# Hybrid decoder layer with 32 experts: reordered router, another selection of the top four, split waits around the experts

### What does this kernel compute?

```python
def hybrid_layer(h, mem, ...):                       # h: 256 tokens x 1024, float32
    p = rms_norm(h, norm_mix_g) @ w_in
    h = h + concatenate([nsa_mixer(p...), rwkv7_mixer(p...)]) @ w_out
    h = h + memory_cross_attention(rms_norm(h, norm_x_g), rms_norm(mem, norm_mem_g), ...)
    h = h + moe_ffn(rms_norm(h, norm_ffn_g), router_w, router_b, mlp1_w, mlp1_b, mlp2_w, mlp2_b)
    return h

def moe_ffn(x, ...):
    logits = x @ router_w + router_b                 # 32 experts
    top_v, top_i = lax.top_k(logits, 4)
    gate = jax.nn.softmax(top_v)
    # each expert e on the tokens that chose it, then the weighted sum over a token's four experts:
    #   clamped_swiglu(x @ mlp1_w[e] + mlp1_b[e]) @ mlp2_w[e] + mlp2_b[e]
```

### What was edited?

Eleven matmuls of constants are put at the start of TensorE's program, and five ahead of its wait for the chosen experts; nobody reads their result. The router multiplies the residual hT instead of the gained copy hnT, with the gain put into the router's weights. The sum of squares after the cross-attention is made in two parts, ahead of the logits' transposition, and the second half of the row transposes comes behind it. The top four are found by replacing the four largest logits of a row and comparing with the row before (`match_replace`, `not_equal`). The places need two matmuls instead of three, count from 1, and the gates are computed behind `choose(0)`. The gather signals its two halves apart; the first item starts after the first half's slots and two of its four bias products. In the last item the scatter of the item before and the first turn of the activation come earlier, and the end signals each half row apart.

```diff
+LEAST = -3e38
...
-        lw, le, key, pick = (view(kf, 64 * i, TT, NE) for i in range(4))
-        chosen, place = view(kf, 256, TT, NE), view(kf, 320, TT, NE)
+        lw, left = (view(kf, 72 * i, TT, NE + 8 - TOPK) for i in range(2))
+        le = view(kf, 192, TT, NE)
+        chosen = view(kf, 256, TT, NE)
...
+            def keep_busy(times):
+
+                for _ in range(times):
+                    pe.matmul(psum[:, 7, 0:P], ones[:, :], ones[:, :], start=True, stop=True)
+
             xsum = tile("xss", freed=("rms_ready", 1))
             t = tile("job", J_LORA, freed=("lora_taken", 1))
             pe.wait_ge(sem("eps_set"), 1)
+            keep_busy(11)
...
-            def summed(which, n):
-
-                pe.wait_ge(sem("squares_added"), 4 * n + 4)
-                t = tile("ss", which, freed=("token_rs", 5 * n + 1))
+            def summed(which):
+
+                pe.wait_ge(sem("squares_added"), 4)
+                t = tile("ss", which, freed=("token_rs", 1))
                 for tt in range(TT):
                     for c in range(2):
                         mm = pe.matmul(t[:, NE * tt:NE * tt + NE], sqs[:, c, tt * P:(tt + 1) * P], ones[:, 0:NE],
                                        start=c == 0, stop=c == 1)
                 mm.then_inc(sem("tile_ready"), 1)
+
+            def crossed_sum(last):
+
+                pe.wait_ge(sem("part_squares" if last else "squares_added"), 8)
+                if not last:
+                    tile("ss", "crossed", freed=("token_rs", 6))
+                t = psum[:, tiles["ss", "crossed"][0], :]
+                for tt in range(TT):
+                    for c in range(2 if last else 1):
+                        part = sq[1][:, c] if last else sqs[:, 0]
+                        mm = pe.matmul(t[:, NE * tt:NE * tt + NE], part[:, tt * P:(tt + 1) * P], ones[:, 0:NE],
+                                       start=not last and tt == 0, stop=last and c == 1, skip_group_check=True)
+                if last:
+                    mm.then_inc(sem("tile_ready"), 1)
...
-                pe.wait_ge(sem("hn_scaled"), j + 5)
+                pe.wait_ge(sem("h_added"), j + 5)
                 for k in (2 * j, 2 * j + 1):
                     r = slice(NE * (k % 4), NE * (k % 4) + NE)
-                    mm = pe.matmul(logits[r, 0:T], rw[:, k, :], hnT[:, k, :], start=k < 4, stop=k >= 4,
+                    mm = pe.matmul(logits[r, 0:T], rw[:, k, :], hT[:, k, :], start=k < 4, stop=k >= 4,
...
             turn_rows(0)
+            crossed_sum(False)
             router_step(3)
-            turn_rows(1)
+            crossed_sum(True)
             pe.wait_ge(sem("logits_T"), 1)
             t = tile("logits", freed=("chosen", 1))
             for tt in range(TT):
                 mm = pe.matmul(t[:, tt * NE:(tt + 1) * NE], logT[:, tt * P:(tt + 1) * P], ident32[:, :],
                                start=True, stop=True)
             mm.then_inc(sem("tile_ready"), 1)
-            summed("crossed", 1)
-
+            turn_rows(1)
+
+            keep_busy(5)
             pe.wait_ge(sem("chosen"), 1)
             t = tile("places", freed=("places", 1))
-            pe.matmul(t[:, 0:NE], before[:, :], chosen[:, 0, :], start=True, stop=True)
-            pe.matmul(t[:, NE:2 * NE], ones[:, :], chosen[:, 0, :], start=True, stop=False)
-            pe.matmul(t[:, NE:2 * NE], before[:, :], chosen[:, 1, :], start=False, stop=True) \
+            pe.matmul(t[:, 0:2 * NE], before[:, :], chosen[:, :, :], start=True, stop=False, skip_group_check=True)
+            pe.matmul(t[:, NE:2 * NE], ones[:, :], chosen[:, 0, :], start=False, stop=True, skip_group_check=True) \
               .then_inc(sem("tile_ready"), 1)
             t = tile("counts", freed=("places", 2), bank=6)
             pe.matmul(t[:, 0:NE], ones[:, :], chosen[:, 0, :], start=True, stop=False)
                     for tt in range(TT):
                         mm = pe.matmul(psum[:, 4 + k // 4, k % 4 * PAIR:(k % 4 + 1) * PAIR], h[:, tt, k * P:(k + 1) * P],
                                        sel[:, tt, :], start=tt == 0, stop=tt == 1)
-                mm.then_inc(sem("gathered"), 1)
+                    if k % 4 == 3:
+                        mm.then_inc(sem("gathered"), 1)
...
+                    if stage == 0 and n == 0 and k == 4:
+                        pe.wait_ge(sem("slots_in"), 2)
...
+                        if last and par and n and k == 3:
+                            turn_act(i, 0)
...
+            def turn_act(i, n):
+
+                pe.wait_ge(sem("swiglu"), i * 2 + 2 + n)
+                pe.wait_ge(sem("act_out"), i * 2 + 1 + n)
+                for m in (2 * n, 2 * n + 1):
+                    mm = pe.transpose(psum[:, 6, m * P:(m + 1) * P], actv[:, m * P:(m + 1) * P], ident[:, :])
+                mm.then_inc(sem("act_turned"), 1)
+
+            def second(i, n, sides, stage):
+
+                pe.wait_ge(sem("act_out"), i * 2 + 2 + n)
+                for q in sides:
+                    for m in range(2):
+                        at = 16384 + 4096 * n + 2048 * q + 1024 * m
+                        if at % PIECE == 0:
+                            landed(i, at // PIECE, stage)
+                        for o2 in range(2):
+                            mm = pe.matmul(psum[64 * o2:64 * o2 + 64, 7, :],
+                                           actT[:, 2 * n + m, 64 * q:64 * q + 64],
+                                           ring[:, at + 512 * o2:at + 512 * o2 + 512],
+                                           start=at == 16384, stop=at == 24576 - 1024)
+                        if (at + 1024) % PIECE == 0:
+                            mm.then_inc(sem("piece_used"), 1)
 
             def item(j, par, stage, ahead=None, last=False):
                 i = j * 2 + par
                 first = stage == 0
-                pe.wait_ge(sem("slots_in"), j * 2 + 2)
+                pe.wait_ge(sem("slots_in"), 1 if first else j * 2 + 2)
                 pe.wait_ge(sem("hot"), i + 1)
                 pe.wait_ge(sem("swiglu"), i * 2 + 1)
-                for g in range(4):
-                    n, half, r = g // 2, g % 2, slice(NE * g, NE * g + NE)
-                    pe.matmul(psum[64 * half:64 * half + 64, 4 + n, :], hot[r, :], bias1[r, :], start=True, stop=False)
-                hidden(i, par, 0, stage, ahead)
+                for g in range(2 if first else 4):
+                    hidden_bias(g)
+                hidden(i, par, 0, stage, ahead, last)
                 pe.wait_ge(sem("gated"), i + 1)
                 pe.wait_ge(sem("y_out"), i + 1)
                 for tt in range(TT):
                     mm = pe.transpose(psum[:, 7, tt * P:(tt + 1) * P], selg[:, tt, :], ident[:, :])
                 mm.then_inc(sem("gated_turned"), 1)
+                if last and par:
+                    scatter(1 - par)
                 if first:
                     pe.wait_ge(sem("gate_spread"), 1)
                     for tt in range(TT):
                         mm = pe.transpose(psum[:, 6, tt * P:(tt + 1) * P],
                                           gate4[:, tt, :, :].rearrange("p a b -> p (a b)"), ident[:, :])
                     mm.then_inc(sem("gate_turned"), 1)
-                hidden(i, par, 1, stage, ahead)
+                if first:
+                    for g in range(2, 4):
+                        hidden_bias(g)
+                hidden(i, par, 1, stage, ahead, last)
                 if first:
                     pe.wait_ge(sem("gate_taken"), 1)
-                for n in range(2):
-                    pe.wait_ge(sem("swiglu"), i * 2 + 2 + n)
-                    pe.wait_ge(sem("act_out"), i * 2 + 1 + n)
-                    for m in (2 * n, 2 * n + 1):
-                        mm = pe.transpose(psum[:, 6, m * P:(m + 1) * P], actv[:, m * P:(m + 1) * P], ident[:, :])
-                    mm.then_inc(sem("act_turned"), 1)
-                    if n == 0 and first:
-                        for g in range(4):
-                            r = slice(NE * g, NE * g + NE)
-                            pe.matmul(psum[:, g, :], gateT[r, g // 2, :], bias2[r, :], start=True, stop=False,
-                                      skip_group_check=True)
-                    elif n == 0:
-                        scatter(1 - par)
-                if par and not last:
+                pe.wait_ge(sem("selgT"), i + 1)
+                if last and par:
+                    second(i, 0, (0,), stage)
+                    turn_act(i, 1)
+                    second(i, 0, (1,), stage)
+                    second(i, 1, (0,), stage)
+                    pe.wait_ge(sem("late_in"), 16)
+                    second(i, 1, (1,), stage)
+                    return
+                turn_act(i, 0)
+                if first:
+                    for g in range(4):
+                        r = slice(NE * g, NE * g + NE)
+                        pe.matmul(psum[:, g, :], gateT[r, g // 2, :], bias2[r, :], start=True, stop=False,
```

(106 more changed lines are left out.)

### What does the profiler show before the change?

The page is one execution under the profiler, slowest core; times in us unless marked ns, Lnnn a source line. Parts: engine busy times, 40 slices in busy tenths (PEclk is TensorE's granted clock), DMA queues, the critical chain, the costliest instruction groups (busy, mean ns, idle before and its releaser), DMA issues.

```text
span 1301.8 us, 19017 instructions
## 1 busy us (share of the span) xinstructions
PE 1238.4 (95%) x7706; PEld 631.9 (49%) x7706; DVE 362.0 (28%) x851; ACT 191.5 (15%) x436; POOL 53.5 (4%) x104
## 2 busy tenths in 40 slices
PE   7999899899989999998999999999999998989897
PEld 6888788788873433333233443433433232333322
DVE  4457654332336212111121211112211111212111
ACT  2332354312320000000000000000000000000000
POOL 5210011101010000000000000000000000000000
PEclk9999999799999999999999999999999999999999
DMA  7343411069177999999999999999999999999996
GB/s 254 130 147 112 163 35 66 3 265 381 53 319 288 427 429 427 428 428 428 430 428 428 425 408 423 428 427 428 428 428 429 428 428 429 427 429 428 428 428 277
DMA packets 35910, 442.60 MB, mean 340 GB/s; under 512 B 3984, under 2 KB 4112, under 8 KB 6032
## 3 DMA queue, kind: packets, MB, share of 16 engines
q1 hardware_dynamic: 35280, 440.76, 81.2%
q10 hardware_dynamic: 576, 1.05, 0.2%
HBM read 440.75 MB, written 1.05 MB: 339 GB/s over the span
## 4 chain that ended last, share of the span: by engine, by line
PE 64%; DMA 31%; DVE 2%; ACT 1%; issue 1%; POOL 0%; SPq 0%; DVEq 0%; ACTq 0%
DMA sb_ring<-in_mlp_w 31%; PE ps L934 22%; PE ps L993 9%; PE ps L321 9%; PE ps L900 3%; PE ps L909 2%; PE ps L669 2%; PE ps L799 2%; PE ps L764 2%; PE ps L535 2%; PE ps L950 1%; PE ps L334 1%; PE ps L970 1%; PE ps L410 1%; PE ps L393 1%
## 5 line engine op out<-in xcount | busy, mean ns | idle before, releaser
L934 PE MATMUL ps<-sb_ring,sb_xv 128*64 128x512 f32 x1960 | 439.5, 596 | 31.6 <-DMA sb_ring<-in_mlp_w 30.6
L934 PEld LDWEIGHTS ps<-sb_ring,sb_xv 128*64 128x64 f32 x1960 | 133.6, 137 | 312.9 <-issue 252.5
L993 PE MATMUL ps<-sb_ring,sb_xv 128*64 128x512 f32 x1024 | 228.2, 596 | 0.0
L1508 DVE TENSOR_SCALAR sb_early<-ps 128x256 f32<-128x256 f32 x64 | 27.2, 425 | 637.8 <-PE ps L934 637.8
L993 PEld LDWEIGHTS ps<-sb_ring,sb_xv 128*64 128x64 f32 x1024 | 71.7, 137 | 133.0 <-issue 131.2
L1549 ACT ACTIVATE sb_early<-sb_early 128x256 f32<-128x256 f32 (+2 forms) x69 | 28.2, 408 | 515.6 <-DVE sb_early L1508 511.8
L1549 ACT ACTIVATE sb_early<-ps 128x512 f32<-128x512 f32 (+4 forms) x46 | 23.6, 515 | 285.7 <-PE ps L993 267.6
L900 PE MATMUL ps<-sb_early,sb_hnT 128*128 128x128 f32 x512 | 61.5, 280 | 0.8 <-DVE sb_early L1383 0.8
L909 PE MATMUL ps<-sb_early 64*128 64x512 f32 x248 | 61.6, 615 | 0.0
L900 PEld LDWEIGHTS ps<-sb_early,sb_hnT 128*128 128x128 f32 x512 | 60.0, 196 | 1.0 <-DVE sb_early L1383 1.0
L321 PE MATMUL ps<-sb_hnT,sb_wsl 128*128 128x256 f32 x256 | 56.1, 379 | 0.0
(11 more groups left out here) (356 smaller groups left out, 1063.2 us busy)
## 6 DMA issues: line engine op xcount, KB each, us to landing
sb_ring<-in_mlp_w SPq DMA_DIRECT2D x184, 2048.0 KB, 20.7
sb_wsl<-in_w_front SPq DMA_DIRECT2D x31, 1024.0 KB, 4.9
sb_ring<-in_mlp_w SPq DMA_DIRECT2D x5, 1024.0 KB, 11.3
sb_wsl<-in_mlp_w SPq DMA_DIRECT2D x3, 1024.0 KB, 7.7
sb_spare<-in_mlp_w SPq DMA_DIRECT2D x2, 1024.0 KB, 8.5
sb_wsl<-in_w_values SPq DMA_DIRECT2D x1, 1120.0 KB, 5.0
sb_wsl<-in_w_front ACTq DMA_DIRECT2D x4, 256.0 KB, 6.7
sb_ox<-in_mem_T SPq DMA_DIRECT2D x1, 1024.0 KB, 11.0
```

What stands on the lines that cost most here:

```text
L934: mm = pe.matmul(psum[64 * half:64 * half + 64, 4 + n, :], xgT[:, k, SLOTS * par:SLOTS * par + SLOTS], w[:, at + 512 * half:at + 512 * hal ...
L993: mm = pe.matmul(psum[64 * o2:64 * o2 + 64, 7, :], actT[:, 2 * n + m, 64 * q:64 * q + 64], ring[:, at + 512 * o2:at + 512 * o2 + 512], sta ...
L1508: dve.tensor_scalar(gl, psum[:, 4 + n, 0:256], 7.0, None, ALU.min).then_inc(sem("glu"), 1)
```

### How fast was the old version?

| | |
|---|---|
| time, median of 3 | 1301.79 us (1301.36 to 1302.33) |
| the profiled execution's own time | 1303.56 us |
| its span in the profile | 1301.8 us, mean granted clock 0.989 |
| TensorE matmul busy | 1238.4 us (95%) |
| VectorE, ScalarE, GpSimd busy | 362.0, 191.5, 53.5 us |
| read from HBM | 440.75 MB, 339 GB/s over the span |
| chain that ended last | PE 64%, DMA 31%, DVE 2%, ACT 1%, issue 1% |

### Faster or slower?

The edit hardly moved the run time (-0.47%).

The changed kernel took 1296.52 us, median of ten (1290.54 to 1298.98), beside 1301.83 us, median of ten, of the kernel before (1297.85 to 1304.35). The ratio is 0.9953 with a 95% interval of 0.9934 to 0.9972, so the gain is 6.1 us (3.6 to 8.6, the interval times 1301.8). The forecast was 1292.0 with a range of 1288.8 to 1295.5: the sign was right, the gain too large. In a later comparison on one chip the same changed kernel had a median of 1290.35 us (1290.17 to 1294.99, five executions) and a ratio of 0.9939 (0.9907 to 0.9970).

A forecast was written before the change was run, and what follows sets the result against it. Bounds: the expert weight stream from 430 us (428 GB/s, DMA engines fully busy) and, before it, the first item's start. Gap 6.8 + start 1.0 + end 2.4 = 10.2 us, less some 0.4: 1292.0 us, range 1288.8 to 1295.5.

The forecast's parts named there:

- The stream passes a shift on: Expert weight stream from 430 us: whatever starts the first item earlier should move the whole stream by as much.
- The start: Kernel start: the first eight matmuls, warmed, free up to 1.8 us, of which data arrivals leave about 1.0.
- The norm: Gap before the first item: transposing the rows behind the logits lets the norm come about 0.9 us earlier.
- The selection: Gap: nine vector steps become six shorter ones, about 1.2 us if a match_replace costs a MAX8's 0.21 us.
- Gates, rank and places: Gap: the gates, one rank step and a place product leave the path, about 1.3 us.
- The gather at full clock: Gap: with five products in it, the gather runs at 0.11 us a product, in 3.6 us, 1.8 us less.
- Slots and biases: Gap's end: splitting the gather's signal and the biases hides about 1.9 us of work; 0.3 us goes off for signals.
- The end: Last item: the last second product starts about 2.3 us earlier and split copies give 0.2; counted as 2.4 us.
- the weights are there by then: Last item: the weights have arrived when the last second product starts about 2.3 us earlier.
- The split copies: End of the kernel: splitting the copies gives 0.2 us.
- the 0.4 us set aside for contention: Whole kernel: some 0.4 us taken off the 10.2 us sum for contention.

### Why was the prediction right in its direction and too large?

The main cause of the measured gain of 6.1 us (ratio 0.9953, 0.9934 to 0.9972) is that the first expert's first hidden product starts earlier and that the weight stream behind it, limited by DMA (428 GB/s at a DMA share of 1.01), moves with it. Between the two profiled executions it starts 6.2 us earlier (390.3 against 396.5 us): 1.5 us come from the start of the kernel, 1.0 from the earlier norm and 3.7 from the pause between the first selection step and the first hidden product. The span is 7.0 us shorter. With the change's start and end kept but all of the pause as before, the pause was 14.1 us long (14.2 before, 10.5 with the whole change), and the ratio was 0.9972 (0.9945 to 0.9999). The two intervals overlap; that the pause makes most of the gain rests on the traces and on executions of like clock. With a mean granted clock of 0.995 or more, the kernel before had a median of 1297.0 us (four executions), the one with the new start and end alone 1295.9 (five), and the whole change with one copy moved in the last item 1291.1 (three), all in one comparison.

- **The stream passes a shift on.** Right. From the first hidden product to the end of the span it was 905.4 us before and 904.6 after, and 903.7 to 906.5 in all eight traces, of six kernels, whose first hidden products started between 382.9 and 396.5 us. The stream's own scatter of 2.8 us is as large as several terms of the sum.
- **The start, 1.0 us.** Right in kind and half again as large, 1.5 us: the first eight matmuls took 1.99 us instead of 3.54, and the last output projection ended 1.5 us earlier. Data arrivals took back little.
- **The norm, 0.9 us.** Right: from the last output projection's end to the end of the sum of squares 3.5 us instead of 4.5.
- **The selection, 1.2 us.** Right: from its first step to the chosen experts 2.0 us instead of 3.1. The prediction counted nine vector steps and six; between the row maxima and the chosen experts the traces have eight and six. Each `match_replace` is two instructions, 0.09 and 0.18 us. The Trainium skill, VectorE: DVE Perf Modes, "Two Vector instructions with no wait between them", lists the pair as two instructions; the trace agrees, with one MATCH_VALUE_LOAD and one MATCH_REPLACE8 for each.
- **Gates, rank and places, 1.3 us.** Nearly: 2.1 us instead of 3.2 from the chosen experts to the gather, 1.1.
- **The gather at full clock, 1.8 us.** This is the first failed step. The prediction took the clock's fall as something that the pause makes and five products prevent. In the profiled execution it fell all the same, at the gather's first products, after idle stretches of only 0.3 and 1.0 us, and the gather took 5.45 us as before. In two other executions of the same code in this part it didn't fall and the gather took 3.84 us. Without the five products the fall came 0.3 us earlier, measured from the first selection step, and the gather took 5.31 us; with the pause filled by one product more ahead and four behind, it took 3.83 us in both profiled executions, but that kernel's ratio (0.9948, 0.9925 to 0.9971) was no lower than the changed kernel's beside it (0.9939, 0.9907 to 0.9970). So the term is worth 1.6 us in some executions and nothing in others, and at the full clock a product took 0.12 us, not 0.11. That the products hold the clock up isn't shown.
- **Slots and biases, 1.9 us less 0.3 for signals.** Right: from the gather's end to the first hidden product 1.0 us instead of 2.5, 1.5.
- **The end, 2.4 us.** The second failed step: "the weights are there by then". The last hidden product's end to the end of the span went from 16.8 to 16.1 us, 0.7. In the new order nothing but a wait stood between the last hidden product and the second layer: 1.4 us, by the trace for ScalarE's copy behind the second sigmoid. With that copy moved ahead it waited 1.3 us for the next weight piece and the 16.1 us stayed. The trace of the kernel before had shown the limit: its last hidden products waited for pieces that came at 1276.4 and 1281.3 us, so the next was due near 1286.2 (an estimate), 1.3 us before the second layer's start. Work taken out of the last item's chain was spent waiting for data. The split copies, put at 0.2 us, gave nothing: from the last second-layer product's end to the span's end it was 7.2 us before and after. The two parts, 2.3 and 0.2, also make 2.5 and not the 2.4 of the sum.

The two failed terms are 1.8 + 1.7 = 3.5 us; the sum of the other terms was 0.7 us too small, counting the 0.4 us set aside for contention, so 9.8 us forecast became 7.0 between the spans. The medians lie less far apart still, 5.3 us, and for that there is a reason that has nothing to do with the steps above. A stretch near 245 us, in the recurrent stage, runs at half clock in some executions and not in others: it lasted 17 us in the trace of either kernel, 10 us in three other traces, and three had none. The traces with it had a mean clock of 0.989 to 0.993, those without 0.996 to 0.998. Two of the ten executions of the changed kernel, with a mean clock of 0.997 and 0.999, took 1290.5 and 1290.8 us, the other eight, at 0.987 to 0.994, took 1294.8 to 1299.0. Between traces whose front stages are the same program, the first selection step came at 379.73 us with 17 us at half clock and at 374.00 without, 5.7 us apart. This is nearly as much as the change is worth, so the median depends on how many executions had it: the same kernel had a median of 1296.52 us in one comparison and 1290.35 us in the other. Like beside like the change is worth more: over both later comparisons the eight executions of the kernel before with a mean clock of 0.995 or more had a median of 1297.0 us, and the five like them of the changed kernel, from the first comparison and a later one, 1290.4, 6.6 us less. The kernel before was profiled only with the stretch, so that those eight lacked it is concluded from their clock. Whether the change makes the stretch rarer isn't shown. The forecast had no term for it and a range of 6.7 us that it alone nearly fills.

What makes the clock fall there isn't settled. In the ten us up to 233.6, where the clock fell in the changed kernel's trace, TensorE was busy for 7.99 us, and for 8.11 us in the same ten us of an execution in which it didn't fall. The Trainium skill, TensorE: Matmul & The Clock Gate, "What's actually happening", says that the point at which the clock changes varies from run to run, as what the gate goes by isn't started anew with the kernel; the traces agree so far as equal code met a clock of 0.50 in one execution and 1.00 in another. Whether the five products make the fall in the pause rarer stays open too: without them one trace was taken, and it had the fall; with them one of three had it.

### What carries over to other kernels?

Ahead of a saturated weight stream, count every microsecond up to the first use of a buffer in full, and behind the last arrival only what follows that arrival: in the last stage, write down when each remaining piece lands before crediting work that is moved out of the way. Treat a recovery of the clock after a short pause as a chance, not as a term, and take several traces before a difference of the clock is put down to the change. Where the clock has such stretches, compare executions of like mean clock, since a median mixes them. Compare intervals between landmarks in the traces (selection to first product, first product to end), which here repeat better than the total (903.7 to 906.5 us for the second, beside spans of 1288.2 to 1295.8 of the changed kernel and its variants).

### What did the runs show of the hardware?

TensorE's clock fell to half after idle stretches of 0.3 and 1.0 us in one execution and stayed up after the same stretches in two others. A stretch at half clock in the middle of the kernel comes and goes between executions: it lasted 17 us in two of the eight traces, 10 us in three and was missing in three, and 17 us of it cost 5.7 us. A wait that the profile puts down to one engine can hide a second one just behind it: the 1.39 us for ScalarE became 1.30 us for the DMA when the copy was moved.
